# Moving the value-page loads of a paged decode attention from GpSimd's DMA queue to SyncE's

## The chip, the cores and the metric

The kernel runs on one core of one Trainium2 chip. The core has five engines with an instruction stream each: TensorE (PE), VectorE (DVE), ScalarE (ACT), GpSimd (POOL) and SyncE (SP), which here only issues DMAs. DMAs are issued by SP and by POOL. The metric is the device time of one launch in microseconds (us). Three runs of the kernel before gave 1473.05, 1473.21 and 1470.3 us, a median of 1473.05 us.

## The reference

One decoder layer is computed for a prompt (1024 tokens) and for eight sample sequences (4 new tokens each, with 1024 past tokens in a paged cache). The part that matters here is the attention of the sample sequences: each sequence has 8 pages of keys and 8 pages of values, found through a page table.

```python
k_past = cache_k[l, page_table].reshape(b_s, past, N_SUB, HEAD_DIM)
v_past = cache_v[l, page_table].reshape(b_s, past, N_HEADS, 2 * HEAD_DIM)
...
s_past = jnp.einsum('bqhd,bkhd->bhqk', q, k_past, preferred_element_type=jnp.float32) * scale
...
a = _diff_weights(jnp.concatenate([s_past, s_new], axis=-1), lam).astype(v.dtype)
out = (jnp.einsum('bhqk,bkhe->bqhe', a[..., :p_len], v_past, preferred_element_type=jnp.float32)
       + jnp.einsum('bhqk,bkhe->bqhe', a[..., p_len:], v, preferred_element_type=jnp.float32))
```

Around it stand an adaLN modulation, an input projection, the causal attention of the prompt, a short convolution, the output projection with the router, a mixture of 32 experts and a final norm.

## The kernel before

The kernel is written by hand: each engine has its own program, the order in it is the order of the source, and the engines meet through semaphores (`wait_ge`). The stages run one after the other on PE: adaLN, projection of q, k and v, convolution gates, prompt attention (some 500 to 650 us into the span), decode attention (650 to 775 us), output projection and router (782 to 920 us), experts, final combination.

**Decode on PE** (`for g in range(2 * NSEQ + 4)`, line 714). The keys of sequence s come in two halves of four pages; half n = 2s or 2s + 1. Step g of the loop transposes the four pages of half g (line 672), multiplies queries with half g - 1 (line 682), and then, on even steps, brings the weights of sequence g/2 - 2 into transposed form (line 699), on odd steps multiplies the weights with the values of sequence (g - 5)/2 (lines 709 and 710). So the values of sequence s are used in step 2s + 5, and a sequence takes two steps. The last use of values is that of sequence 7 in step 19. Then the outputs are picked together (line 731) and the output projection begins.

**Buffers.** A key half lies in one of three buffers `kseq` (256 KB a page, 1 MB a half), the values of a sequence in one of two buffers `vseq` (8 pages, 2 MB) with the four new rows in `vnew`. The loads of half n wait until PE has transposed half n - 3 (`kp_ps`), those of the values of s until the values of s - 2 have been used (`do_ps`).

**Key loads on SP** (`load_keys`, line 414). For each page SP reads the page number from the table in SBUF into a register (`page_of`, line 355: a TENSOR_LOAD and two register instructions) and then issues the DMA (line 421). SP loads the keys of sequence 0 at the end of the convolution, then waits until the last prompt queries are padded (`qz_done` 8) and issues four small DMAs for the router (lines 426 to 429), and then the keys of sequences 1 to 7. After those of sequence 2 it issues the load of the output projection's weights `wout` (4 MB, line 434), which go where the prompt's keys and values lie.

**Value loads on POOL** (`load_values`, line 1632). POOL reads the page numbers itself and issues the value DMAs (line 1637) in its own queue: sequences 0 and 1 after the blocks i = 2 and i = 4 of the prompt attention, the other six after the prompt attention, each as `do_ps` allows.

**After decode** SP loads the gate rows once all pages are transposed (`kp_ps` 64), and the shift and scale rows once `do_ps` is 8 and the outputs are picked.

Of the kernel before, what the change touches and what calls it, by code (L numbers as in the profile page):

```python
# [19 lines left out]
P = 128  # L20
# [3 lines left out]
NSEQ, LNEW = 8, 4  # L24
# [5 lines left out]
PAGES = 8  # L30
NG, EPG = 4, 8
NE = NG * EPG
# [67 lines left out]
def build(nc, consts, x_prompt, x_sample, cache_k, cache_v, state_conv, page_table, c_prompt, c_sample,  # L100
# [6 lines left out]
    kc = cache_k.rearrange("l n p h d -> (l n) p (h d)")  # L107
# [16 lines left out]
    with ExitStack() as ctx:  # L124
# [228 lines left out]

        def page_of(eng, s, p):
            return eng.value_load(pt_sb[0:1, s * PAGES + p:s * PAGES + p + 1], min_val=0, max_val=kc.shape[0] - 1)

        def lead_of_wout(c):
            return woutH[0][:, c, :] if c < 3 else woutH[1][:, c - 3, :]
        W = S

        @block.sync
        def _(sp):
# [48 lines left out]
            sp.dma_start(pt_sb[:, :], page_table.rearrange("b n -> (b n)").rearrange("(a n) -> a n", a=1)).then_inc(S["page_in"], 16)  # L411
            sp.wait_ge(W["page_in"], 16)

            def load_keys(s):
                for g in range(2):
                    n = 2 * s + g
                    if n >= 3:
                        sp.wait_ge(W["kp_ps"], 4 * (n - 2))
                    for j in range(4):
                        page = page_of(sp, s, 4 * g + j)  # L420
                        sp.dma_start(kseq[n % 3][:, j, :], kc[bass.ds(page, 1)].rearrange("o p c -> p (o c)")).then_inc(S[f"kseq_in{n % 3}"], 16)

            sp.dma_start(pick[:, :, :], consts[:, NKEPT:].rearrange("p (h n) -> p h n", h=HEADS)).then_inc(S["const_in"], 16)
            load_keys(0)
            sp.wait_ge(W["qz_done"], 8)
            sp.dma_start(wrt[:, :, 0:NG], w_router_grp[0].rearrange("(c p) n -> p c n", p=P)).then_inc(S["wout_in"], 16)
            sp.dma_start(wrt[:, :, NG:NG + NE], w_router_exp[0].rearrange("(c p) n -> p c n", p=P)).then_inc(S["wout_in"], 16)
            sp.dma_start(brt[:, 0:NG], b_router_grp[0].partition_broadcast(P)).then_inc(S["wout_in"], 16)
            sp.dma_start(brt[:, NG:NG + NE], b_router_exp[0].partition_broadcast(P)).then_inc(S["wout_in"], 16)
            for s in range(1, NSEQ):  # L430
                load_keys(s)
                if s == 2:
                    sp.wait_ge(W["o_ps"], 32)
                    sp.dma_start(wout[:, :, :], w_out_v).then_inc(S["wout_in"], 16)

            sp.wait_ge(W["kp_ps"], 64)
# [1135 lines left out]
        def _(pool):  # L1572
# [57 lines left out]
            pool.dma_start(cs_out, nc_row[2:18, :]).then_inc(S["nc_out"], 16)  # L1630

            def load_values(s):
                if s >= 2:
                    pool.wait_ge(W["do_ps"], s - 1)
                for p in range(PAGES):
                    page = page_of(pool, s, p)
                    pool.dma_start(vseq[s % 2][:, p, :], vc[bass.ds(page, 1)].rearrange("o p c -> p (o c)")).then_inc(S[f"vseq_in{s % 2}"], 16)
                pool.dma_start(vnew[s % 2][:, :], vs_out[LNEW * s:LNEW * s + LNEW, :]).then_inc(S[f"vseq_in{s % 2}"], 16)

            pool.wait_ge(W["page_in"], 16)  # L1640
            pool.wait_ge(W["kv_out0"], 32 * 5)
            for i in range(8):
# [5 lines left out]
                inverse_root(hrs, hss, P, SUBLN_EPS, S["rstdh_done"])  # L1648
                if i == 2:
                    pool.wait_ge(W["nc_out"], 32)  # L1650
                if i in (2, 4):
                    load_values(i // 2 - 1)
            for s in range(2, NSEQ):
                load_values(s)

# [84 lines left out]
```

## Time and profile before

| | |
|---|---|
| Median of three runs | 1473.05 us |
| The profiled execution's own time | 1473.05 us |
| Its span | 1471.3 us, so 1.75 us lie around it |
| PE busy | 1230.7 us (84%) |
| DVE busy | 766.1 us (52%) |
| ACT busy | 553.9 us (38%) |
| POOL busy | 319.1 us (22%) |
| SP's DMA queue (q1) | 187.07 MB, 35.2% of 16 engines' span |
| POOL's DMA queue (q0) | 43.09 MB, 8.6% |
| Key page loads | 64 of 256 KB, 3.7 us to landing (median) |
| Value page loads | 64 of 256 KB, 3.4 us to landing (median) |
| Mean granted TensorE clock | 0.921 of full speed |

PE is the busiest engine, and 61% of the chain of work that ended last is PE's. A busy share is a mean over stages with different limits; the change touches only the decode stage and what stands around it, so that stage is to be read by itself. In the rows "us" is always microseconds from the start of the span for a start, and microseconds for a duration. Instructions that issue DMAs or load registers are not counted as busy, but they stand in the timelines with the queue's name (SPq) or as POOL rows.

### The profile page before, as it was taken

How to read it: one execution, taken by the hardware profiler on the slowest of the kernel's cores; microseconds unless marked ns; L12 is line 12 of the kernel's file. 1: busy time of each engine (PE TensorE's matmuls, PEld its weight loads, DVE VectorE, ACT ScalarE, POOL GpSimd, SP SyncE). 2: the span in 40 equal slices, each digit the busy share in tenths (PEclk: the TensorE clock that was granted, in tenths of full speed). 3: DMA queues.
4: the chain of work that ended last, by engine and by line, in shares of the span. 5: the costliest groups of instructions: out<-in, count | busy, mean ns of one | idle time of the engine just before them, and what ended most of it. 6: DMA issues, size and time to landing. Idle time of an engine off the chain costs nothing.

```text
span 1471.3 us, 19446 instructions
## 1 busy us (share of the span) xinstructions
PE 1230.7 (84%) x5449; PEld 826.1 (56%) x5450; DVE 766.1 (52%) x1127; ACT 553.9 (38%) x762; POOL 319.1 (22%) x361
## 2 busy tenths in 40 slices
PE   4879999999999679978897998268989899889920
PEld 1324444446666446654545886257777777777710
DVE  4773332111101688744434543848754747888747
ACT  3541101000000356542323222047744647787633
POOL 0020100010000112101330001015642424545324
PEclk9999999999999899998977998569999999999965
DMA  8991200011000201219854113238845857787545
GB/s 257 372 351 66 77 27 29 29 48 44 25 19 0 62 23 50 77 35 343 290 183 154 44 43 117 91 134 314 318 177 204 304 192 299 288 334 295 207 172 185
DMA packets 80780, 230.92 MB, mean 157 GB/s; under 512 B 16309, under 2 KB 28853, under 8 KB 68405
## 3 DMA queue, kind: packets, MB, share of 16 engines
q1 hardware_dynamic: 61152, 187.07, 35.2%
q0 software_dynamic: 19568, 43.09, 8.6%
q8 instruction: 33, 0.54, 0.1%
q14 instruction: 27, 0.22, 0.0%
HBM read 220.54 MB, written 34.21 MB: 173 GB/s over the span
## 4 chain that ended last, share of the span: by engine, by line
PE 61%; DVE 12%; DMA 9%; issue 7%; ACT 5%; DVEq 2%; POOL 2%; SPq 1%; ACTq 1%; POOLq 0%
PE psum L518 22%; PE psum L571 13%; PE psum L599 12%; DMA xg<-h_scratch,gidx 4%; PE psum L617 2%; DMA wada<-in_w_ada_dram 2%; DVE xgL L1522 2%; PE psum L672 2%; PE psum L626 2%; ACT pexp L938 1%; DVEq L338 1%; PE psum L660 1%; PE psum L709 1%; PE psum L805 1%; PE psum L751 1%
## 5 line engine op out<-in xcount | busy, mean ns | idle before, releaser
L571 PE MATMUL psum<-wqkv,hT 128*128 128x512 f32 (+1 forms) x432 | 188.7, 597 | 0.0
L599 PE MATMUL psum<-hT,wcv 128*128 128x352 f32 x576 | 170.9, 459 | 0.0
L1514 DVE TENSOR_TENSOR wguL<-wgu,wguH 128x2048 fp32r<-128x2048 f32 x64 | 146.7, 2294 | 41.6 <-ACT wguH L1056 39.3
L518 PE MATMUL psum<-wguH,xgH 128*128 128x512 f32 x320 | 131.3, 410 | 32.2 <-DVE xgL L1522 32.2
L599 PEld LDWEIGHTS psum<-hT,wcv 128*128 128x128 f32 x576 | 109.3, 190 | 60.6
L571 PEld LDWEIGHTS psum<-wqkv,hT 128*128 128x128 f32 (+1 forms) x432 | 78.2, 183 | 104.0 <-issue 104.0
L1056 ACT CAST wguH<-wgu 128x2048 fp32r<-128x2048 f32 x64 | 120.4, 1911 | 22.1 <-issue 10.0
L518 PE MATMUL psum<-wguH,xgL 128*128 128x512 f32 x320 | 127.1, 397 | 0.0
L518 PE MATMUL psum<-wguL,xgH 128*128 128x512 f32 x320 | 127.0, 397 | 0.0
L617 PE MATMUL psum<-kT,qz 128*128 128x512 f32 (+3 forms) x192 | 76.9, 515 | 19.7 <-ACT pexp L938 18.4
L518 PEld LDWEIGHTS psum<-wguH,xgH 128*128 128x128 f32 x320 | 61.5, 192 | 49.5 <-issue 37.8
L1582 POOL TENSOR_SCALAR small<-small 128x1 f32<-128x1 f32 (+3 forms) x36 | 22.1, 614 | 297.3 <-ACT ajunk L947 103.5
L1518 DVE TENSOR_TENSOR wdnL<-wdn,wdnH 128x2048 fp32r<-128x2048 f32 x32 | 73.2, 2288 | 16.4 <-ACT wdnH L1060 16.4
L1686 POOL COPY sidx<-yidx 128x1 int32 (+1 forms) x40 | 38.1, 952 | 178.9 <-ACT yrow L1081 178.9
L1228 DVE TENSOR_TENSOR cuT<-psum,cg_sb 128x352 f32<-128x352 f32 (+1 forms) x12 | 6.2, 513 | 133.6 <-ACT cg_sb L924 133.6
L1680 POOL DMA_INDIRECT xg<-h_scratch,gidx x40 | 67.1, 1678 | 36.0 <-POOL gidx L1677 33.5
L518 PE MATMUL psum<-wdnH,hidH 128*128 128x512 f32 x160 | 67.7, 423 | 6.9 <-issue 5.1
L1060 ACT CAST wdnH<-wdn 128x2048 fp32r<-128x2048 f32 x32 | 61.0, 1907 | 27.9 <-issue 27.8
L518 PEld LDWEIGHTS psum<-wguH,xgL 128*128 128x128 f32 x320 | 61.5, 192 | 13.5
L518 PEld LDWEIGHTS psum<-wguL,xgH 128*128 128x128 f32 x320 | 61.6, 192 | 11.8
L924 ACT COPY cg_sb<-psum 128x352 f32<-128x352 f32 x12 | 5.4, 452 | 162.2 <-PE psum L599 162.2
L518 PE MATMUL psum<-woutH,mixH 128*128 128x512 f32 (+1 forms) x144 | 59.1, 411 | 7.6 <-DVE mixL L1361 7.6
(274 smaller groups left out, 2306.4 us busy)
## 6 DMA issues: line engine op xcount, KB each, us to landing
wgu<-in_w_gate_dram SPq DMA_DIRECT2D x32, 1024.0 KB, 5.0
wgu<-in_w_up_dram SPq DMA_DIRECT2D x32, 1024.0 KB, 7.6
wdn<-in_w_down_dram SPq DMA_DIRECT2D x32, 1024.0 KB, 7.4
wada<-in_w_ada_dram SPq DMA_DIRECT2D x24, 1024.0 KB, 8.3
kseq<-in_cache_k_dram SPq DMA_DIRECT2D x64, 256.0 KB, 3.7
vseq<-in_cache_v_dram POOLq DMA_DIRECT2D x64, 256.0 KB, 3.4
yg<-y_scratch SPq DMA_DIRECT2D x16, 512.0 KB, 5.2
wqkv<-in_w_in_dram SPq DMA_DIRECT2D x1, 6144.0 KB, 23.8
```

The source lines that it names most:

```text
L518: ins = mm(out, r32(x(c)), r32(w(c)), start=(begin and c == 0 and k == 0), stop=(end and c == chunks - 1 and k == 2))
L571: last = mm(psum[0:n, 2 + j, :], hT[:, c, P * t:P * t + n], wqkv[:, c, AW * j:AW * j + AW], start=(c == 0), stop=(c == DC - 1))
L599: last = mm(psum[:, 3 * (n % 2) + j, 0:TB], wcv[i % 2][:, c, j, :], hT[:, c, TB * tb:TB * tb + TB], start=(c == 0), stop=(c == DC - 1))
L617: last = mm(psum[:, 2 * u + a // 512, 0:b - a], qz[i % 2][:, u, h, :], kT[:, h, a:b], start=True, stop=True)
L626: last = mm(psum[:, 6 + i % 2, P * h:P * h + P], adT[:, kt, :], v_sb[:, kt, P * h:P * h + P], start=(kt == 0), stop=(kt == i))
L672: last = tr(psum[:, 4 + n % 2, P * c:P * c + P], kseq[half % 3][:, n % 4, P * c:P * c + P], ident)
L1056: nc.scalar.copy(r32(wguH[slot][:, g, :, :]), wgu[slot][:, g, :, :]).then_inc(S["wguH_done"], 1)
L1060: nc.scalar.copy(r32(wdnH[slot][:, :, :]), wdn[slot][:, :, :]).then_inc(S["wdnH_done"], 1)
L1514: TT(r32(wguL[slot][:, g, :, :]), wgu[slot][:, g, :, :], wguH[slot][:, g, :, :], ALU.subtract).then_inc(S["wguL_done"], 1)
L1518: TT(r32(wdnL[slot][:, :, :]), wdn[slot][:, :, :], wdnH[slot][:, :, :], ALU.subtract).then_inc(S["wdnL_done"], 1)
L1680: nc.gpsimd.indirect_dma_start(xg[b][:, :], None, h2_dram, bass.IndirectOffsetOnAxis(ap=gidx[b][:, 0:1], axis=0), bounds_check=TOK - 1, oo ...
L1686: nc.gpsimd.tensor_copy(sidx[b][:, :], yidx[:, bass.ds(j, 1)]).then_inc(S["sidx_done"], 1)
```

## The change

The value loads move from POOL's program to SP's. SP issues everything in one order: keys of 0, keys of 1, values of 0, keys of 2, values of 1, `wout` and the four router loads, keys of 3, values of 2, and so on to values of 7. POOL no longer reads the page table. SP takes one more wait ahead of the first keys (`nc_out` 32, two small stores of POOL that read a buffer under `vseq`), and loses the wait for `qz_done` 8. What the loads wait for (`kp_ps`, `do_ps`) is unchanged.

```diff
@@ SP's program
             sp.wait_ge(W["page_in"], 16)
+            sp.wait_ge(W["nc_out"], 32)
+            def page_of(s, p):
+                return sp.value_load(pt_sb[0:1, s * PAGES + p:s * PAGES + p + 1], min_val=0, max_val=kc.shape[0] - 1)
...
+            def load_values(s):
+                if s >= 2:
+                    sp.wait_ge(W["do_ps"], s - 1)
+                for p in range(PAGES):
+                    page = page_of(s, p)
+                    sp.dma_start(vseq[s % 2][:, p, :], vc[bass.ds(page, 1)].rearrange("o p c -> p (o c)")).then_inc(S[f"vseq_in{s % 2}"], 16)
+                sp.dma_start(vnew[s % 2][:, :], vs_out[LNEW * s:LNEW * s + LNEW, :]).then_inc(S[f"vseq_in{s % 2}"], 16)
 
             sp.dma_start(pick[:, :, :], consts[:, NKEPT:].rearrange("p (h n) -> p h n", h=HEADS)).then_inc(S["const_in"], 16)
             load_keys(0)
-            sp.wait_ge(W["qz_done"], 8)
-            sp.dma_start(wrt[:, :, 0:NG], ...)      (and three more: wrt, brt, brt)
-            for s in range(1, NSEQ):
-                load_keys(s)
-                if s == 2:
+            for s in range(NSEQ):
+                if s + 1 < NSEQ:
+                    load_keys(s + 1)
+                load_values(s)
+                if s == 1:
                     sp.wait_ge(W["o_ps"], 32)
                     sp.dma_start(wout[:, :, :], w_out_v).then_inc(S["wout_in"], 16)
+                    sp.dma_start(wrt[:, :, 0:NG], ...)      (and three more: wrt, brt, brt)
@@ POOL's program
-            def load_values(s):
...
-            pool.wait_ge(W["page_in"], 16)
-            pool.wait_ge(W["kv_out0"], 32 * 5)
             for i in range(8):
...
                 inverse_root(hrs, hss, P, SUBLN_EPS, S["rstdh_done"])
-                if i == 2:
-                    pool.wait_ge(W["nc_out"], 32)
-                if i in (2, 4):
-                    load_values(i // 2 - 1)
-            for s in range(2, NSEQ):
-                load_values(s)
```

SP's instructions before, where half 2 of the keys ends and half 3 begins, at the start of decode (`kseq_121`, `kseq_119` are two of the three key buffers, `kp_ps` counts transposed pages):

```order
L421 DMA kseq_121<-in_cache_k_dram 128x512
L355 TENSOR_LOAD pt_sb [waits kp_ps]
L355 ISA x2
L421 ISA
L421 DMA kseq_119<-in_cache_k_dram 128x512
L355 TENSOR_LOAD pt_sb
```

SP's instructions now, where half 3 of the keys ends (`vseq_122` is the value buffer of sequence 0):

```order
L421 DMA kseq_119<-in_cache_k_dram 128x512
L412 TENSOR_LOAD pt_sb
L412 ISA x2
L428 ISA
L428 DMA vseq_122<-in_cache_v_dram 128x512
L412 TENSOR_LOAD pt_sb
L412 ISA x2
```

Half 3 still stands behind the wait for the first four transposed pages; where half 4 followed it, eight value pages follow now, each with its own page-number load.

SP's instructions before, after the keys of sequence 2 (`wout` is the output projection's weights, `o_ps` counts finished prompt blocks):

```order
L421 DMA kseq_121<-in_cache_k_dram 128x512
L434 DMA wout<-in_w_out_dram 128x8x1024 [waits o_ps]
L355 TENSOR_LOAD pt_sb [waits kp_ps]
L355 ISA x2
L421 ISA
L421 DMA kseq_119<-in_cache_k_dram 128x512
L355 TENSOR_LOAD pt_sb
```

SP's instructions now, after the keys of sequence 2 and the values of sequence 1 (`vnew_125` is that sequence's new rows, `wrt` and `brt` the router's weights and biases):

```order
L428 DMA vseq_123<-in_cache_v_dram 128x512
L429 DMA vnew_125<-out_dram 4x512
L439 DMA wout<-in_w_out_dram 128x8x1024 [waits o_ps]
L440 DMA wrt<-in_w_router_grp_dram 128x8x4
L441 DMA wrt<-in_w_router_exp_dram 128x8x32
L442 DMA brt<-in_b_router_grp_dram 128x4
L443 DMA brt<-in_b_router_exp_dram 128x32
L412 TENSOR_LOAD pt_sb [waits kp_ps]
L412 ISA x2
L421 ISA
L421 DMA kseq_119<-in_cache_k_dram 128x512
```

Sixteen value pages and two `vnew` loads now stand ahead of `wout`, and the four router loads stand between `wout` and half 6 of the keys.

## Rows read from the trace of the kernel before

**Rows 1.** Timeline of PE in decode: start, duration, instruction, count, idle before it.

```profile
666.59 1.94 PE L672 MATMUL psum<-cst,kseq 128*128 128x128 f32 x8 [3.10 <-ACT kTh L983]
...
670.33 2.57 PE L672 MATMUL psum<-cst,kseq 128*128 128x128 f32 x12
...
686.07 1.09 PE L672 MATMUL psum<-cst,kseq 128*128 128x128 f32 x8 [0.68 <-DMA kseq<-in_cache_k_dram]
...
696.84 1.89 PE L709 MATMUL psum<-vseq,aTs 128*32 128x512 f32 x16
...
740.60 1.09 PE L672 MATMUL psum<-cst,kseq 128*128 128x128 f32 x8
...
768.88 3.64 PE L709 MATMUL psum<-vseq,aTs 128*32 128x512 f32 x16 [0.45 <-DVE aTs L1331]
```

**Rows 2.** Windows of two steps each: stretch, length, busy time by engine, granted clock, DMA.

```profile
686.07:699.63 13.56, 12.50 (x92) 7.51 (x93) 5.51 (x15) 3.71 (x8) 4.94 (x9) 0.87 0.99 354
...
740.60:754.78 14.18, 12.57 (x94) 7.83 (x93) 5.51 (x15) 5.25 (x10) 4.83 (x9) 0.88 0.65 195
754.78:768.88 14.10, 12.76 (x72) 7.14 (x71) 3.25 (x14) 2.65 (x6) 4.83 (x9) 0.60 0.51 159
```

**Rows 3.** Timeline of SP, 480 to 830 us: start, time from first to last, line, count.

```profile
596.32 0.40 SPq L426 DMA_DIRECT2D wrt<-in_w_router_grp_dram  x1
...
599.19 69.21 SPq L421 DMA_DIRECT2D kseq<-in_cache_k_dram  x16
668.44 0.43 SPq L434 DMA_DIRECT2D wout<-in_w_out_dram  x1
...
751.57 2.92 SPq L319 DMA_DIRECT2D gate_as<-mod_scratch  x8
```

**Rows 4.** Chain of waits, 650 to 700 us: start, duration, what.

```profile
664.78 0.34 SPq L421
...
665.87 0.34 SPq L421
...
673.36 12.67 DMA kseq<-in_cache_k_dram
```

**Rows 5.** Key page DMAs of sequence 0: duration in ns, first and last start in us.

```profile
L421 SPq DMA_DIRECT2D kseq<-in_cache_k_dram x8: 337/338/362, 495.4 to 503.1; - x8
```

**Rows 6.** Key page DMAs of half 3, and their time to landing.

```profile
L421 SPq DMA_DIRECT2D kseq<-in_cache_k_dram x4: 337/338/338, 655.6 to 658.9; - x4
...
DMA to landing us min/median/max: 3.2/3.4/3.5
```

**Rows 7.** Key page DMAs of halves 4 and 5, and their time to landing.

```profile
L421 SPq DMA_DIRECT2D kseq<-in_cache_k_dram x8: 337/338/346, 660.0 to 668.1; - x8
...
DMA to landing us min/median/max: 2.8/3.0/3.4
```

**Rows 8.** Key page DMAs of half 6, right behind wout, and their time to landing.

```profile
L421 SPq DMA_DIRECT2D kseq<-in_cache_k_dram x4: 337/338/757, 669.6 to 673.4; - x4
...
DMA to landing us min/median/max: 12.0/12.8/13.3
```

**Rows 9.** DMA traffic of all queues, 668.4 to 686.1 us.

```profile
DMA packets 2316, 6.54 MB, mean 370 GB/s; under 512 B 153, under 2 KB 153, under 8 KB 2315
...
q1 hardware_dynamic: 2315, 6.53, 98.9%
```

**Rows 10.** Timeline of POOL, 490 to 800 us: start, duration, instruction, idle before it.

```profile
503.90 0.52 POOL L1630 DMA_DIRECT2D out_dram<-nc_row  x1
...
584.83 0.66 POOL L1637 DMA_DIRECT2D vseq<-in_cache_v_dram  x1
...
686.61 0.65 POOL L1637 DMA_DIRECT2D vseq<-in_cache_v_dram  x1 [39.00 <-issue]
...
694.66 0.54 POOL L1637 DMA_DIRECT2D vseq<-in_cache_v_dram  x1 [0.62 <-issue]
```

**Rows 11.** Window of PE: stretch, length, busy, granted clock, DMA share, GB/s.

```profile
668.00:672.00 4.00, 4.00 (x19) 0.50 0.85 270
```

More of the change, by code:

```diff
@@ L352, in r32 @@
             return ap.bitcast(F32R)
-        def page_of(eng, s, p):
-            return eng.value_load(pt_sb[0:1, s * PAGES + p:s * PAGES + p + 1], min_val=0, max_val=kc.shape[0] - 1)
         def lead_of_wout(c):
@@ L419, in load_keys @@
                     for j in range(4):
-                        page = page_of(sp, s, 4 * g + j)
+                        page = page_of(s, 4 * g + j)
                         sp.dma_start(kseq[n % 3][:, j, :], kc[bass.ds(page, 1)].rearrange("o p c -> p (o c)")).then_inc(S[f"kseq_in{n % 3}"], 16)
+            def load_values(s):
[5 more added lines that the diff above has]
+                sp.dma_start(vnew[s % 2][:, :], vs_out[LNEW * s:LNEW * s + LNEW, :]).then_inc(S[f"vseq_in{s % 2}"], 16)
             sp.dma_start(pick[:, :, :], consts[:, NKEPT:].rearrange("p (h n) -> p h n", h=HEADS)).then_inc(S["const_in"], 16)
             load_keys(0)
-            sp.wait_ge(W["qz_done"], 8)
[L426 to L429, printed above, removed]
-            for s in range(1, NSEQ):
-                load_keys(s)
-                if s == 2:
+            for s in range(NSEQ):
[3 more added lines that the diff above has]
+                if s == 1:
                     sp.wait_ge(W["o_ps"], 32)
                     sp.dma_start(wout[:, :, :], w_out_v).then_inc(S["wout_in"], 16)
+                    sp.dma_start(wrt[:, :, 0:NG], w_router_grp[0].rearrange("(c p) n -> p c n", p=P)).then_inc(S["wout_in"], 16)
+                    sp.dma_start(wrt[:, :, NG:NG + NE], w_router_exp[0].rearrange("(c p) n -> p c n", p=P)).then_inc(S["wout_in"], 16)
+                    sp.dma_start(brt[:, 0:NG], b_router_grp[0].partition_broadcast(P)).then_inc(S["wout_in"], 16)
+                    sp.dma_start(brt[:, NG:NG + NE], b_router_exp[0].partition_broadcast(P)).then_inc(S["wout_in"], 16)
             sp.wait_ge(W["kp_ps"], 64)
@@ L1630, in _ @@
             pool.dma_start(cs_out, nc_row[2:18, :]).then_inc(S["nc_out"], 16)
-            def load_values(s):
[L1633 to L1638, printed above, removed]
-            pool.wait_ge(W["page_in"], 16)
-            pool.wait_ge(W["kv_out0"], 32 * 5)
             for i in range(8):
```

## The prediction

> **What bounds the kernel now.** The page puts PE at 84% of the span and on most of the chain that ended last, but the change touches only the decode stage, so I read that stage alone, first PE's timeline, then windows of one sequence each, then SP's and POOL's own rows. PE goes through a sequence (two steps of its loop, here called a pair) in 13.6 to 14.2 us, of which 12.5 are busy [rows 1, 2]: the reader is to see that PE hardly waits, and that where it does (0.68 us ahead of the pages at 686.07) it waited for a key load that stood behind wout [rows 1, 4]. Decode is thus bound by PE, with two queues feeding it side by side: SP sends 8 key pages for a sequence and POOL 8 value pages.
>
> What a page costs its issuing engine is the number on which everything hangs. SP's page DMAs stand 1.10 us apart even in a quiet stretch: 8 pages from 495.4 to 503.1 are 7 steps of 1.10 [rows 5]. The DMA instruction is 0.34 of it [rows 4]; the rest is the load of the page number and the register work behind it, done again for each page. In decode 12 pages go out back to back from 655.6 to 668.1, which is 11 steps of 1.14 us [rows 6, 7]. POOL's is the same size: 8 pages start within 686.61 to 694.66, 7 steps of 1.15 [rows 10]. So before, SP needs 8 x 1.14 = 9.1 us of each 13.6 and POOL 8 x 1.15 = 9.2 us and a vnew. Both fit, because they run beside each other. POOL's first two sequences of values even go out inside prompt attention (the second at 584.83), long before decode [rows 10].
>
> **The change part by part.** *Moved to SP:* 64 value pages and 8 vnew loads, all of them inside decode or right at its edge, since the values of sequence 0 now stand behind half 3 of the keys, and that half waits for the first transposed pages. One sequence then costs SP 16 x 1.14 = 18.24 us, and a vnew adds 0.37 (the eight small row loads of the gates go out in 2.92 us [rows 3]): 18.6 us, against the 13.6 to 14.2 that PE needs. SP becomes the bound, by 4.4 to 5 us a sequence.
>
> Now the order of the queue with these steps, from the row at 658.9 (last page of half 3 [rows 6], nothing ahead of it changes):
> Values of 0 take 8 x 1.14, the last at 668.0. With vnew and four pages, half 4's last is at 668.0 + 0.37 + 4.56 = 673.0, landed 3.0 later [rows 7] at 676.0; PE wanted it at 670.33 [rows 1], so it is already 5.7 us late. Half 5's last is at 677.5, the values of 1 end at 686.6, and wout goes out at 686.6 + 0.38 + 0.37 = 687.4 (before 668.44 [rows 3]). The four router loads add what they took before, from 596.32 to the next page at 599.19, 2.9 us [rows 3]: half 6 goes out from 687.4 + 0.43 + 2.9 = 690.7 to 694.1.
> Half 6 lands behind wout's 4 MB. Before, from wout's issue to that landing went 686.03 - 668.44 = 17.6 us [rows 3, 4], in which the 16 DMA engines moved 6.54 MB at 370 GB/s and were full [rows 9]; the same load gives 687.4 + 17.6 = 705.0, instead of 686.07. The time before wout's issue is made of pages, the time behind it of bytes.
> Half 7 ends at 698.7. The values of 2 go out from 699.8 to 707.8, half 8 ends at 712.7, half 9 at 717.3. The values of 3 wait until those of 1 are used: 705.0 + 13.56 [rows 2] = 718.6, and 0.76 of page preparation stands behind the wait, so 719.4 (1.0 later than SP was free). From here SP is the bound without a gap: values of 4 from 738.0, of 5 from 756.6, and half 14 ends at 756.6 + 7 x 1.14 + 0.37 + 4 x 1.14 = 769.5, landed 3.4 later [rows 6] at 772.9. Its pages were transposed from 740.60 on [rows 1]: 32.3 us later.
> From that point PE has everything: half 15 lands at 774.1 + 3.4, ahead of its step. The values of 7 wait for those of 5 (772.9 + 14.2 = 787.1 [rows 2]), go out from 787.9 to 795.9 and land by 799.3 (3.4, as the keys of [rows 6]); PE reaches them at 772.9 + 28.3 = 801.2 (before 768.88 [rows 1]). So they are covered by 2.0 us. The shift of the end of decode is 32.3 us, at PE's old speed.
>
> *Clock.* Ahead of the pages at 666.59 PE had been idle for 3.10 us, and in 668 to 672 the granted clock was 0.50, that is 1.2 instead of 2.4 GHz [rows 1, 11]; sixteen value products take 1.89 us at the one level and 3.64 at the other [rows 1]. SP-bound pairs leave PE idle for some 4.5 us each, so I expect such a fall in each pair. While SP is the bound PE has that slack to pay with; it costs only where PE's own time is on the path: in the pair from 705.0 to 718.6, and from 772.9 on. Nothing lost is one end. For the other, 12.5 us busy at 0.87 would be some 11 at full clock and, by the ratio of the two value rows (1.93), 21 at half: 7 us more in each of the two pairs at 705 and 773, 14 in all (the pair behind them stood at 0.60 already [rows 2]). I take 2.7 us, nearer to nothing, as before such falls left pairs at 0.87 and 0.88.
>
> *Taken from POOL:* the issue of 64 pages. POOL's rows in prompt attention end long before the next queries are wanted, and in decode it has nothing else to do, so this gives 0 (a gain above 1 us would need a waiter for POOL there, and the only such waits are those of the prompt's head norms, before and after the pages). *Wait for nc_out:* the stores go out at 503.90 [rows 10], so the first keys move from 495.4 to some 508, and PE uses them after 650; 0. *Router loads later:* the first to ask for them is ACT in step 9, which comes after 718.6, with their landing before 705; the 2.9 us of issue are in the sum. Their small packets ahead of half 6 may delay its landing; that costs from 0 up to about the 2.9 us that their issue takes, and I take 0, as these gaps lie in the 17.6 us of full engines anyway. *Gate rows* go out behind the values of 7 at some 796.7 to 800, and the shift rows behind them wait for the picked outputs, after 801; covered, with 0 to 2 us if the cover is gone.
>
> The sum: 32.3 + 2.7 = 35 us on the profiled execution's own 1473.05 us (span 1471.3 and 1.75 around it), which is also the median: 1508 us. Ends of the page step: with the quiet 1.10 the 92 pages from 658.9 to half 14's last save 3.7 us, so +31; with the 1.25 of the stretch full of wout's traffic (669.6 to 673.4, 3 steps [rows 8]) they add 10, so +45.
>
> What the Trainium skill says is weighed here and carries no number above. Rows 4 and 5 show a page taking its issuer 1.10 us, and 256 KB at the 370 GB/s of rows 9 is 0.71 us of transfer. The page "DMA: Bandwidth & Descriptors", section "Issuing engines are not separate DMA queues", holds that starting DMAs on several engines only saves the sequencer's time to initiate them, "which is usually small relative to the DMA itself". The first half the trace bears out (both queues share full engines); the second it does not, as 1.10 is more than 0.71, because of the page-number load. By the rule the change would cost next to nothing, the third rival below.
>
> **The rivals.** *(A) PE at half clock becomes the bound.* If the idle spells keep the clock at 0.50 for whole pairs, the pair's busy time grows to the 21 us worked out above and passes SP's 18.6: four pairs behind wout cost 2.4 us more each, and the one at 773 a few more. For it: 0.60 in 754 to 769 [rows 2]. Against: at full occupancy the row before it stood at 0.88. It would give 1473 + 35 + 12 = 1520 us. *(B) Only part of it shows*, because the two-sequence lead of values and the three key buffers hide more than I reckon, or pages go out closer when no wait stands between them. Against: rows 5 to 7 have no wait within them either. Half the shift, 1490 us. *(C) Nothing changes:* the issue of pages stays under the transfers. It needs a page step of at most (13.6 - 0.37) / 16 = 0.83 us, and no run of pages in the trace goes below 1.10. 1473 us. *(D) Faster.* Its place is the stretch from 668 to 700, where before wout, keys and POOL's values crowded full DMA engines [rows 2, 9]; with one ordered queue the keys that are wanted next go first, and PE's 1.06 us idle of each pair [rows 2] falls away, 8 x 1.06 = 8 us: 1465 us. It decides only below the same step of 0.83 us, and a faster landing of values is worth nothing, since the value products wait for nothing or for DVE [rows 1].
>
> **How the numbers follow.** The forecast, SP as the bound (1500 to 1518), has 0.75; A 0.12, B 0.06, C 0.04, D 0.03. The predicted time is the forecast's, 1508. The range 1498 to 1522 takes in the quiet page step without a clock loss (1502) with room below for a smaller gap at wout, A, and half of the slow page step; it leaves out B, C, D and the far end of the slow step. Measurement tells 0.2% (3 us) from no change: faster is D, 0.03; same is C with nothing of B, 0.04; slower is the rest, 0.93.
>
> **What would show it.** SP's timeline has pages 1.10 to 1.15 us apart without waits from 658.9 on, key halves of a pair some 18.6 us apart, values of 0 first at about 660; wout at 687; PE's waits for kseq (DMA) grow from almost nothing to some 25 to 30 us, in idle spells of 4 to 5 us ahead of each even step; decode's last value product starts at about 801 to 806; everything behind it is shifted by the same and unchanged in length. The value products wait for no DMA. I am wrong if page steps fall under 1 us, if PE's idle names ACT or DVE instead of the key DMA, or if the shift grows behind decode.

## The result and the profile after

The changed kernel takes 1511.08 us (median of 4 runs, 1504.9 to 1517.83) against 1471.67 us (1470.17 to 1473.21) on the same chips: a ratio of 1.0269, with a 95% interval of 1.0221 to 1.0317, so it is slower by 33 to 47 us. The forecast was 1508 us, in a range of 1498 to 1522.

The profiled execution took 1509.24 us, with a span of 1507.4 us, 36.1 us over the span before. Where these lie is read from PE's first and last instruction of each stage. I call "decode" the time from PE's first key-page transposition to its first pick product (line 731 before): 775.1 - 650.9 = 124.2 us before, 816.6 - 647.7 = 168.9 us after, 44.7 us more. The stages ahead of it were 3.2 us shorter, the output projection and routing 1.9, the experts 4.4, and the end 0.9 us longer; none of these holds changed work, and in other profiles of unchanged stages they scatter by as much (below). So the change costs decode some 40 to 45 us. In these two profiles 23.8 us of it arise before PE starts on half 6 (59.0 us after its first transposition, 35.2 before the change), the other 20.8 behind that point.

SP's timeline of the changed kernel from the start of decode on (start, time from the first to the last of the row, line, count). It answers [rows 3] to [rows 8]:

```profile
656.75 8.40 SPq L428 DMA_DIRECT2D vseq<-in_cache_v_dram  x8
665.20 0.37 SPq L429 DMA_DIRECT2D vnew<-out_dram  x1
666.53 8.08 SPq L421 DMA_DIRECT2D kseq<-in_cache_k_dram  x8
675.38 8.95 SPq L428 DMA_DIRECT2D vseq<-in_cache_v_dram  x8
684.37 0.37 SPq L429 DMA_DIRECT2D vnew<-out_dram  x1
684.79 0.40 SPq L439 DMA_DIRECT2D wout<-in_w_out_dram  x1
685.25 0.92 SPq L440 DMA_DIRECT2D wrt<-in_w_router_grp_dram  x1
686.21 9.52 SPq L441 DMA_DIRECT2D wrt<-in_w_router_exp_dram  x1
695.76 2.95 SPq L442 DMA_DIRECT2D brt<-in_b_router_grp_dram  x1
698.76 0.43 SPq L443 DMA_DIRECT2D brt<-in_b_router_exp_dram  x1
700.46 8.08 SPq L421 DMA_DIRECT2D kseq<-in_cache_k_dram  x8
709.32 8.02 SPq L428 DMA_DIRECT2D vseq<-in_cache_v_dram  x8
...
728.36 8.04 SPq L428 DMA_DIRECT2D vseq<-in_cache_v_dram  x8
...
746.61 8.40 SPq L428 DMA_DIRECT2D vseq<-in_cache_v_dram  x8
...
799.94 8.42 SPq L428 DMA_DIRECT2D vseq<-in_cache_v_dram  x8
```

Two things are to be seen. Eight pages take 8.0 to 8.4 us from the first issue to the end of the last (8.95 in one group), and up to the values of 6 nothing stands between the groups but page preparation and a vnew: SP rests only ahead of the values of 7 (799.94), where it waits 6.5 us for PE. The value groups start 18.2 to 19.0 us apart (709.32, 728.36, 746.61). And the router's four loads, which took 2.9 us in the old place up to the next page, 2.1 of them their own [rows 3], hold SP from 685.25 to 699.19, 13.9 us; one instruction alone, the load of 128 KB in pieces of 128 bytes, takes 9.52 us to issue, right behind the 4 MB of wout.

PE's timeline of the changed kernel, the first row of the even steps and the last value products; it answers [rows 1]:

```profile
672.77 4.00 PE L681 MATMUL psum<-cst,kseq 128*128 128x128 f32 x16 [7.13 <-DMA kseq<-in_cache_k_dram]
...
706.70 4.00 PE L681 MATMUL psum<-cst,kseq 128*128 128x128 f32 x16 [18.34 <-DMA kseq<-in_cache_k_dram]
...
725.45 3.71 PE L681 MATMUL psum<-cst,kseq 128*128 128x128 f32 x16 [3.01 <-DMA kseq<-in_cache_k_dram]
...
744.25 4.00 PE L681 MATMUL psum<-cst,kseq 128*128 128x128 f32 x16 [4.14 <-DMA kseq<-in_cache_k_dram]
...
781.27 4.00 PE L681 MATMUL psum<-cst,kseq 128*128 128x128 f32 x16 [4.00 <-DMA kseq<-in_cache_k_dram]
...
811.34 3.49 PE L718 MATMUL psum<-vseq,aTs 128*32 128x512 f32 x16 [3.39 <-issue]
```

The idle spell in front of each even step is a wait for a key DMA; the largest is the 18.34 us at half 6. Where the kernel before had 0.7 us of such waits on PE (2.2 in its second profile, e11), the changed kernel's list of waits has (total, times, longest):

```profile
PE psum L681 <- DMA kseq<-in_cache_k_dram: 39.2, 6, 18.3
```

Windows of the changed kernel in the same stretches (columns as in [rows 2]):

```profile
706.70:725.45 18.75, 14.99 (x92) 8.84 (x92) 5.51 (x15) 4.30 (x9) 0.00 (x0) 0.76 0.76 224
725.45:744.25 18.80, 14.21 (x93) 8.83 (x93) 5.51 (x15) 5.35 (x10) 0.00 (x0) 0.78 0.76 227
...
781.27:798.97 17.70, 16.69 (x93) 9.09 (x93) 5.52 (x15) 3.71 (x8) 0.00 (x0) 0.64 0.57 171
798.97:811.34 12.37, 8.10 (x72) 4.91 (x72) 6.20 (x16) 2.65 (x6) 0.00 (x0) 0.85 0.62 194
```

A pair takes 18.3 to 18.8 us instead of 13.6 to 14.2, and with 76% the DMA engines have room left, where before they were at 99% in the pair at 686.07 and PE hardly waited. So full DMA engines are not what bounds these pairs; e4 tests it.

### The profile page after: what moved, and what is told of

The parts are those of the page before. It is cut to its first block, busy times and chain, and to the rows that moved or that the text cites. A ratio compares the mean times of both kernels' runs of the same rounds, so it can differ in the third digit from the quotient of the medians.

```text
span 1507.4 us, 19444 instructions
## 1 busy us (share of the span) xinstructions
PE 1230.2 (82%) x5449; PEld 825.6 (55%) x5450; DVE 765.7 (51%) x1127; ACT 554.9 (37%) x762; POOL 282.1 (19%) x289
## 4 chain that ended last, share of the span: by engine, by line
PE 56%; DVE 11%; issue 8%; DMA 7%; SPq 7%; ACT 5%; DVEq 2%; POOL 2%; ACTq 1%; POOLq 0%
PE psum L527 21%; PE psum L580 12%; PE psum L608 11%; DMA xg<-h_scratch,gidx 3%; SPq L412 3%; PE psum L626 2%; DMA wada<-in_w_ada_dram 2%; DVE xgL L1531 2%; DVEq L338 2%; PE psum L635 2%; ACT pexp L947 1%; SPq L428 1%; SPq L421 1%; PE psum L669 1%; PE psum L760 1%
## 5 line engine op out<-in xcount | busy, mean ns | idle before, releaser
L580 PEld LDWEIGHTS psum<-wqkv,hT 128*128 128x128 f32 (+1 forms) x432 | 78.0, 182 | 103.0 <-issue 103.0
L1065 ACT CAST wguH<-wgu 128x2048 fp32r<-128x2048 f32 x64 | 120.8, 1911 | 19.4 <-issue 10.3
L626 PE MATMUL psum<-kT,qz 128*128 128x512 f32 (+3 forms) x192 | 77.7, 520 | 19.5 <-ACT pexp L947 18.2
L681 PE MATMUL psum<-cst,kseq 128*128 128x128 f32 x256 | 54.0, 376 | 45.6 <-DMA kseq<-in_cache_k_dram 39.2
L681 PEld LDWEIGHTS psum<-cst,kseq 128*128 128x128 f32 x256 | 40.8, 191 | 60.9 <-DMA kseq<-in_cache_k_dram 45.2
L1322 DVE COPY kTh<-psum 128x512 f32<-128x512 f32 x32 | 22.1, 692 | 94.8 <-PE psum L681 94.8
L527 PEld LDWEIGHTS psum<-wguH,xgL 128*128 128x128 f32 x320 | 61.1, 191 | 13.4
```

The costliest lines, as they stand in the source:

```text
L527: ins = mm(out, r32(x(c)), r32(w(c)), start=(begin and c == 0 and k == 0), stop=(end and c == chunks - 1 and k == 2))
L580: last = mm(psum[0:n, 2 + j, :], hT[:, c, P * t:P * t + n], wqkv[:, c, AW * j:AW * j + AW], start=(c == 0), stop=(c == DC - 1))
L626: last = mm(psum[:, 2 * u + a // 512, 0:b - a], qz[i % 2][:, u, h, :], kT[:, h, a:b], start=True, stop=True)
L681: last = tr(psum[:, 4 + n % 2, P * c:P * c + P], kseq[half % 3][:, n % 4, P * c:P * c + P], ident)
L1065: nc.scalar.copy(r32(wguH[slot][:, g, :, :]), wgu[slot][:, g, :, :]).then_inc(S["wguH_done"], 1)
```

## The experiments

The theory (T1) is that SP's issue time is the bound: the steps of the pages, and a hold of the router loads behind wout that the prediction did not have. The rival (T2) takes a different form in each experiment: mostly, that bytes in a single queue are what costs. Decode's length from the profile is the sharp measure here, since the kernel before ranged over 1461 to 1482 us in these sessions. It comes from one profile for each kernel: in e3, e6 and e7 the profiled execution was 3 to 5 us longer than the median of its kernel's runs, so their decode may be that much too long. The ratio of e9 rests on two runs, the others on four or ten. The second column splits decode at PE's first transposition of half 6. This is all of them:

| | decode, us | up to half 6 + from there, us | ratio to before (95%) |
|---|---|---|---|
| before; once more (e11) | 124.2; 126.1 | 35.2 + 89.1; 35.7 + 90.4 | 1 |
| changed; once more (e12) | 168.9; 166.5 | 59.0 + 109.9; 58.1 + 108.4 | 1.0269 (1.0221 to 1.0317) |
| e1 router loads early | 153.5 | 52.8 + 100.7 | 1.0182 (1.0144 to 1.0219) |
| e2 before, router loads behind wout | 131.0 | 39.9 + 91.2 | 1.0049 (1.0016 to 1.0081) |
| e3 before, extra reads on SP | 144.0 | 53.1 + 90.9 | 1.0077 (1.0051 to 1.0103) |
| e4 e1 with fixed value pages | 134.5 | 45.6 + 89.0 | 1.0064 (1.0034 to 1.0093) |
| e5 router loads ahead of wout | 159.7 | 56.7 + 103.0 | 1.0201 (1.0157 to 1.0244) |
| e6 e1 with values of 0 and 1 early | 142.8 | 34.6 + 108.3 | 1.0073 (1.0043 to 1.0103) |
| e7 e1, four numbers a read | 143.6 | 49.7 + 93.9 | 1.0093 (1.0070 to 1.0117) |
| e8 e6 and e7 together | 128.8 | 34.3 + 94.6 | 1.0016 (0.9987 to 1.0046) |
| e9 half of the values on POOL | 145.3 | 49.1 + 96.2 | 1.0155 (1.0101 to 1.0209) |
| e10 before, four numbers a read | 126.2 | 34.5 + 91.7 | 0.9999 (0.9977 to 1.0022) |

### The router loads (e1, e2, e5)

e1 puts the four loads of the changed kernel back where they were:

```diff
             load_keys(0)
+            sp.wait_ge(W["qz_done"], 8)
+            sp.dma_start(wrt[:, :, 0:NG], ...)      (and three more)
             for s in range(NSEQ):
...
                     sp.dma_start(wout[:, :, :], w_out_v).then_inc(S["wout_in"], 16)
-                    sp.dma_start(wrt[:, :, 0:NG], ...)      (and three more)
```

> The changed kernel, with the four router loads back where they were, behind the wait for the last padded queries and ahead of half 2 of the keys. Theory T1: SP's issue time is the bound, in two parts, 16 pages of 1.10 us a sequence, and a stall of the router loads' issue behind wout (13.9 us from 685.25 to 699.19 where 2.9 were reckoned). Then the stall goes: half 6 goes out right behind wout and lands with the end of wout's bytes, about 17 us after wout's issue instead of 22, SP is ahead by some 10 us from there on, and the whole ends 8 to 11 us below the changed kernel, at 1.019 to 1.022 of the kernel before. Theory T2: the single queue is the bound by its bytes (everything behind 4 MB of wout), and the router loads only waited for them; then half 6 still lands when it did, and nothing is gained (1.026 to 1.028).

Decode fell from 168.9 and 166.5 to 153.5 us, 14.2 us under their mean. The whole was expected 8 to 11 us lower, at 1.019 to 1.022, and came to 1.0182. T2 falls in this form: the bytes in the queue are the same, and 1.026 lies outside the interval. The wait for `qz_done`, which comes back with the loads, is off the path, as the keys behind it go out at 592 us. SP's timeline in e1, with wout and half 6 one page step apart again:

```profile
690.12 0.39 SPq L444 DMA_DIRECT2D wout<-in_w_out_dram  x1
691.81 8.08 SPq L421 DMA_DIRECT2D kseq<-in_cache_k_dram  x8
```

PE waits 14.03 us for half 6 instead of 18.34, and SP is 13.7 us further on behind it: the values of 3 go out 67.0 us after the first transposition instead of 80.7.

e2 does this one part alone: in the kernel before, the four loads move to right behind wout and the values stay on POOL.

```diff
-            sp.wait_ge(W["qz_done"], 8)
-            sp.dma_start(wrt[:, :, 0:NG], ...)      (and three more)
             for s in range(1, NSEQ):
                 load_keys(s)
                 if s == 2:
                     sp.wait_ge(W["o_ps"], 32)
                     sp.dma_start(wout[:, :, :], w_out_v).then_inc(S["wout_in"], 16)
+                    sp.dma_start(wrt[:, :, 0:NG], ...)      (and three more)
```

> The kernel before, with only the four router loads moved to right behind wout; the values stay on POOL. T1: SP is held for some 10 to 14 us behind wout, so half 6 goes out at about 682 instead of 669.6 and lands at about 686 to 688, half 7 behind it; PE's wait for half 6 grows from 0.7 to about 3 us and half 7 is late by 1 to 2 us: the kernel is 2 to 6 us slower (1.001 to 1.004). T2: nothing, since half 6 had to wait for wout's bytes in any case.

SP's timeline in e2:

```profile
669.25 0.43 SPq L430 DMA_DIRECT2D wout<-in_w_out_dram  x1
669.72 0.58 SPq L431 DMA_DIRECT2D wrt<-in_w_router_grp_dram  x1
670.35 9.57 SPq L432 DMA_DIRECT2D wrt<-in_w_router_exp_dram  x1
679.96 3.50 SPq L433 DMA_DIRECT2D brt<-in_b_router_grp_dram  x1
683.50 0.43 SPq L434 DMA_DIRECT2D brt<-in_b_router_exp_dram  x1
684.70 4.78 SPq L421 DMA_DIRECT2D kseq<-in_cache_k_dram  x5
```

The hold is the same 14.2 us, without a single value page in the queue. With SP otherwise at 9 us of work a pair it costs little: PE waits 5.34 us for half 6 (about 3 was expected), decode is 131.0 us (4.9 to 6.8 more) and the ratio 1.0049, 2.4 to 12 us by its interval. T2 said nothing would change, and 1 lies outside the interval. The same hold costs 14 us where SP is the bound.

e5 swaps the order in the changed kernel:

```diff
+                    sp.dma_start(wrt[:, :, 0:NG], ...)      (and three more)
                     sp.dma_start(wout[:, :, :], w_out_v).then_inc(S["wout_in"], 16)
-                    sp.dma_start(wrt[:, :, 0:NG], ...)      (and three more)
```

> The changed kernel with one swap: the four router loads go out directly ahead of wout instead of directly behind it. Decode is measured from PE's first key-page transposition to its first pick product: 124.2 us in the kernel before, 168.9 in the changed one, 153.5 in e1_router_early. T1 (the issue of DMAs made of small pieces is held up only while a big transfer fills the queue ahead of them): the four are issued in some 3 to 5 us, wout that much later, and decode takes 155 to 159 us. T2 (they cost their 14 us wherever they stand in decode): 168 to 170 us.

SP's timeline in e5:

```profile
688.38 0.58 SPq L440 DMA_DIRECT2D wrt<-in_w_router_exp_dram  x1
689.00 1.06 SPq L441 DMA_DIRECT2D brt<-in_b_router_grp_dram  x1
690.10 0.43 SPq L442 DMA_DIRECT2D brt<-in_b_router_exp_dram  x1
690.58 0.43 SPq L443 DMA_DIRECT2D wout<-in_w_out_dram  x1
```

The same instruction issues in 0.58 us, directly ahead of wout, and in 9.52 us directly behind it. Decode took 159.7 us, just over the 155 to 159 expected: the order behind a large transfer, and not their place in decode, makes most of SP's hold (13.9 us against 2.6 here). Of the 14.2 us that decode loses by these loads the order is 8.0, the mean of the changed kernel less e5. The other 6.2 (e5 less e1) stay with their place in decode, and that is more than SP's 2.6 us of issue; what makes up the rest was not looked into.

### The page step (e3, e4, e7, e10)

e3 gives the kernel before nothing but SP's time: 13 reads of page numbers for a sequence, used for nothing.

```diff
+            def read_numbers(s):
+                for p in range(13):
+                    page_of(sp, s, p)
             for s in range(1, NSEQ):
                 load_keys(s)
+                read_numbers(s - 1)
```

> The kernel before, with 13 more page-number reads for each of sequences 0 to 6 on SP, behind the keys of the next sequence, whose numbers are used for nothing; no DMA is moved. Each read with its register work is the 0.76 us of a page step that is not its DMA, so SP needs 8 x 1.10 + 13 x 0.76 = 18.7 us a sequence, as the changed kernel does. T1: decode is bound by SP and grows by some 28 to 34 us, from 1.019 to 1.024 of the kernel before, with PE waiting for key DMAs that land 3 us after they are issued. T2 (bytes in one queue, not issue time): within 0.3% of the kernel before.

Decode grew to 144.0 us, 18 to 20 us over the kernel before, with every DMA on the queue that it had; T2 says nothing would change. The size expected was 28 to 34, and the chain of waits in e3 shows why (start, duration, what):

```profile
661.46 0.28 SPq L355
661.77 0.15 SPq L355
...
662.02 0.26 SPq L355
...
662.57 0.27 SPq L355
```

A read alone takes 0.55 us from start to start and not 0.76: the other 0.2 belongs to the address work of the page's DMA. So SP needed 8.8 + 13 x 0.57 = 16.2 us a sequence (the key groups start at 722.8, 738.7 and 755.4), not 18.7. Where the growth lies is shown by PE's timeline in e3, at halves 6, 12 and 14:

```profile
706.20 4.00 PE L677 MATMUL psum<-cst,kseq 128*128 128x128 f32 x16 [15.41 <-DMA kseq<-in_cache_k_dram]
...
748.42 1.09 PE L677 MATMUL psum<-cst,kseq 128*128 128x128 f32 x8 [0.50 <-DMA kseq<-in_cache_k_dram]
...
763.32 1.09 PE L677 MATMUL psum<-cst,kseq 128*128 128x128 f32 x8 [1.21 <-DMA kseq<-in_cache_k_dram]
```

Almost all of it, 17.4 to 17.9 us, is there before half 6: the 26 reads ahead of wout send it out 31.8 us after the first transposition instead of 17.6, and the landing adds 3.7 (see e9). From half 6 on decode takes 90.9 us, as in the kernel before (89.1 and 90.4). So e3 shows what SP's time costs ahead of wout; that SP bounds the pairs behind it is shown by e4, e6 and e7, not by e3. The profiled execution also took longer in stages that the edit doesn't touch (experts 431.5 us against 428.9) and was the longest of its ten runs, so for the whole the interval of the ratio is the better guide: 7.5 to 15 us, below the 1.019 to 1.024 expected and above T2's 1.003.

e4 is e1 without the read for the value pages. It leaves out the lookup of the values in the page table: it takes pages 8s to 8s + 7.

```diff
-                    page = page_of(s, p)
-                    sp.dma_start(vseq[s % 2][:, p, :], vc[bass.ds(page, 1)]...)
+                    page = s * PAGES + p
+                    sp.dma_start(vseq[s % 2][:, p, :], vc[page:page + 1]...)
```

> As e1_router_early, but the value pages are taken at page numbers that are known when the program is written (8s to 8s + 7), so the table is not read for the values; the values are thus not the right sequence's. All 64 value DMAs stay on SP's queue, with all their bytes. T1: a value page costs SP about 0.38 us instead of 1.10, a sequence 8 x 1.10 + 8 x 0.38 + 0.4 = 12.2 us, below PE's 13.6, so decode is PE's again and only the late start of the values and the queue behind wout are left: 0 to 8 us over the kernel before (1.000 to 1.005). T2: the bytes are in the one queue as before, so it stays at 1.018 or more.

Decode fell by 19.0 us, to 134.5 us, with the same bytes in the same queue. SP's timeline and SP's waits in e4:

```profile
723.23 3.75 SPq L428 DMA_DIRECT2D vseq<-in_cache_v_dram  x8
...
737.43 4.04 SPq L428 DMA_DIRECT2D vseq<-in_cache_v_dram  x8
```

```profile
SPq L428 <- PE psum L720: 15.5, 4, 9.6
```

Eight value pages now go out in 3.75 us instead of 8.4, the groups stand 14.2 us apart, which is PE's pace, and SP waits for PE again (15.5 us in 4 waits, 4.6 in 2 in e1). What is left over before, 8.4 to 10.3 us, was expected as 0 to 8. It comes at the start, as PE's row of half 6 shows:

```profile
696.06 3.66 PE L682 MATMUL psum<-cst,kseq 128*128 128x128 f32 x16 [9.85 <-DMA kseq<-in_cache_k_dram]
```

Wout goes out 27.1 us after the first transposition instead of 17.6, and half 6 is reached after 45.6 us instead of 35.2. From there on decode takes 89.0 us, as before the change (89.1 and 90.4), with all value pages in SP's queue. The edit takes away the read and the address work on its number together: a value page costs 0.49 us instead of 1.10, of which the read is 0.55 by e3.

e7 and e10 read four page numbers with one load. In e7 for all pages of e1, in e10 for the keys of the kernel before:

```diff
-                    for j in range(4):
-                        page = page_of(s, 4 * g + j)
+                    pages = pages_of(s, 4 * g)          (one load, four registers)
+                    for j in range(4):
+                        page = pages[j]
```

> e1_router_early, but SP reads the numbers of four pages in one load (48 loads where there were 128 minus those of sequence 0's keys, and the register work of each page kept). In e3 a read with its register work took 0.57 us, of which the load was 0.27; one in four of these stays, so a page costs some 0.85 to 0.90 us and a sequence about 14.2 us, near PE's 13.6 to 14.2. T1: decode 134 to 142 us, most of the 19 us that fixed numbers saved (134.5). T2 (the number read is not what costs, but the DMA instruction's dependence on a register): the step stays at 1.10 and decode at 153.

> The kernel before with four page numbers a read on SP's keys; values on POOL. T1: SP has 9 us of work in each 13.6, so a cheaper page step is worth nothing there; half 4 may land a little earlier, and half 6 still waits for wout's bytes. Decode 122 to 125 us, the whole within 0.3% of the kernel before. If it is over 3 us shorter, SP was on the path before the change as well.

e7's decode is 143.6 us, 9.9 below e1, a little over the 134 to 142 expected. SP's timeline in e7:

```profile
734.87 5.31 SPq L432 DMA_DIRECT2D vseq<-in_cache_v_dram  x8
740.23 0.37 SPq L433 DMA_DIRECT2D vnew<-out_dram  x1
742.35 5.69 SPq L423 DMA_DIRECT2D kseq<-in_cache_k_dram  x8
...
750.05 5.98 SPq L432 DMA_DIRECT2D vseq<-in_cache_v_dram  x8
```

Eight pages take 5.3 to 6 us, but the next group starts 2.1 us behind the vnew (1.3 in e1), as the register work of four pages now stands ahead of the first. A sequence costs 15.2 us, still over PE's 13.6 to 14.2. In e10 the cheaper step brought nothing (126.2 us where 122 to 125 was expected, ratio 0.9999): before the change SP's step was off the path.

### The start of decode (e6, e8) and the split (e9)

e6 issues the values of 0 and 1 from SP inside prompt attention, as POOL had (`load_keys` takes the halves that it loads):

```diff
             load_keys(0)
...
+            load_values(0)
+            load_values(1)
+            load_keys(1, (0,))
+            load_keys(1, (1,))
-            for s in range(NSEQ):
+            for s in range(1, NSEQ):
                 if s + 1 < NSEQ:
                     load_keys(s + 1)
-                load_values(s)
+                if s >= 2:
+                    load_values(s)
```

> e1_router_early with the values of sequences 0 and 1 issued by SP ahead of half 2 of the keys, inside prompt attention, as POOL did. T1: SP's 16 page steps and two vnew loads (18.4 us) leave the start of decode, wout goes out as early as before (some 18 us after the first transposition), half 6 waits no longer than before, and from there SP needs 18.4 us a sequence while PE needs 13.6; the values of 2 have PE's use of 0 to wait for. Decode 138 to 144 us, so 10 to 15 us less than in e1. T2 (start-up does not matter, SP's total is spread over decode anyway): 150 us or more.

> e6 and e7 together: router loads early, values of 0 and 1 early, four page numbers a read; all 64 value pages stay in SP's queue with their bytes. T1: nothing of the change's cost is left but the small excess of a page step over what PE allows: decode 124 to 130 us, and the whole within 0.4% of the kernel before. If decode stays above 135 us, something of the single queue itself costs that neither T1's parts nor the runs so far show.

e6 took 142.8 us, 10.7 less than e1, as T1 expected: wout goes out at 668.27, 17.3 us after the first transposition, and PE does not wait for half 6 (34.6 us, 35.2 before). Its pairs are still 18.7 us, and from half 6 on it takes 108.3 us, as the changed kernel does. e8 has both edits, and with all 64 value pages in SP's queue decode is back at 128.8 us (124 to 130 expected), 2.7 to 4.6 over the kernel before, the whole at 1.0016 (0.9987 to 1.0046). SP's timeline in e8, with groups 15 us apart:

```profile
716.42 5.31 SPq L432 DMA_DIRECT2D vseq<-in_cache_v_dram  x8
...
731.38 6.02 SPq L432 DMA_DIRECT2D vseq<-in_cache_v_dram  x8
...
746.47 5.67 SPq L432 DMA_DIRECT2D vseq<-in_cache_v_dram  x8
```

e9 is the kernel before with the values of 1, 3, 5 and 7 moved to SP, behind the keys of 2, 4 and 6 and at the end.

```diff
             for s in range(1, NSEQ):
                 load_keys(s)
...
+                if s in (2, 4, 6):
+                    load_values(s - 1)
...
+            load_values(7)
...
@@ POOL's program
-                if i in (2, 4):
-                    load_values(i // 2 - 1)
-            for s in range(2, NSEQ):
+                if i == 2:
+                    load_values(0)
+            for s in range(2, NSEQ, 2):
                 load_values(s)
```

> The kernel before with half the move: the values of sequences 1, 3, 5 and 7 go out on SP, in the places where the changed kernel has them, those of 0, 2, 4 and 6 stay on POOL, and the router loads stay early. Two sequences now cost SP 24 pages, 26.4 us and two vnew, against PE's 27.4 to 28. T1 (SP's issue time): SP just keeps up, and only the values of 1 ahead of wout are paid, some 8 to 9 us: decode (first key transposition to first pick product, 124.2 us before, 153.5 with all values on SP) 128 to 135 us. If the cost went with the number of pages on SP without a threshold, half of e1's 29.3 us would be there, about 139 us.

This expectation missed: 145.3 us, not 128 to 135, though SP has only 26 us of issue for two sequences. PE's timeline and SP's waits in e9:

```profile
698.00 3.77 PE L685 MATMUL psum<-cst,kseq 128*128 128x128 f32 x16 [16.18 <-DMA kseq<-in_cache_k_dram]
...
728.09 3.45 PE L685 MATMUL psum<-cst,kseq 128*128 128x128 f32 x16 [2.78 <-DMA kseq<-in_cache_k_dram]
...
760.08 4.00 PE L685 MATMUL psum<-cst,kseq 128*128 128x128 f32 x16 [3.20 <-DMA kseq<-in_cache_k_dram]
```

```profile
SPq L355 <- PE psum L723: 23.7, 3, 14.5
```

SP stands 23.7 us in three waits for PE's use of values. The longest, 14.5, is ahead of the values of 7, with no keys behind it. The other two, 9.2 us together, are ahead of the values of 3 and 5; the keys of 5 and 7 stand behind them in SP's program and go out in one burst with them, and PE then waits 2.78 and 3.20 us for those keys. So the mean rate of a queue in order does not say whether it keeps up. The larger part is again half 6, 13.4 to 13.9 us: wout goes out 9.2 us later than before, as the expectation had it, and from there to half 6 it takes 22.3 us instead of 17.6. The traces show what fills that time. From 675.7 to 698.0 us the DMA engines moved 8.30 MB at 372 GB/s, 2.11 of them POOL's values of 2 (issued from 683.05 to 691.41), where before 6.54 MB at 370 GB/s went through in 17.6 us, none of them POOL's [rows 9]. e3 has the same: 7.79 MB at 366 GB/s in 21.3 us, 2.11 of them POOL's. With a late wout the values of the other queue go out beside it and take their share of full engines. No run tried this alone.

### The scatter (e11, e12)

> The kernel before once more with a profile, to see how far one profile's stages scatter. Decode 123 to 126 us; the stages ahead of it and behind it may differ by 3 to 5 us each.

> The changed kernel once more with a profile. T1: the router loads are held behind wout again for 13 to 15 us, and decode takes 165 to 172 us. If the hold is much shorter this time and decode with it, the spread of its times (1504.9 to 1517.8) comes from there.

Before once more: 1474.06 us, decode 126.1. Changed once more: 1512.4 us, decode 166.5, with the router loads holding SP from 687.83 to 701.57, 13.7 us. The hold and decode repeat to 2 us; the first use of wqkv moved between 110.4 and 115.7 us over all profiles, and the experts (PE's first to last transposition of gathered rows) between 424.4 and 431.5. The 8.6 us by which the whole grew less than decode are of the size of this scatter. Whether the experts are a bit shorter for a reason in the changed kernel (424.5 and 425.3 against 428.9 and 428.2 us) stays open: the other kernels with all values on SP have 424.4 to 427.5, and e10, with them on POOL, has 426.3.

## Why the prediction was right, and which of its terms was not

The direction and the cause, SP's issue time, were right. That 1508 came so near to 1511 is in part luck: decode was forecast at +35 and grew by 42.5 us (means of two profiles each), and a shorter rest of the kernel hid the difference. By its steps, measured from PE's first transposition (650.9 before, 647.7 after):

- **Page step and pair.** Predicted 1.14 us and 18.6 us; measured 1.10 (8.08 less one DMA over 7 steps) and 18.8, 18.8, 18.3, 18.7. The quiet value was the right one in full decode too, and single held DMAs (1.26 us instead of 0.34 in the group at 675.38) made up the rest. e4 shows what the read and its address work are worth for the value pages: 19.0 us. The ends of the sum (+31, +45) ran over 92 pages; 24 of them, between wout and the values of 3, were behind a wait in the same sum, so the quiet step would have saved some 2.7 us and not 3.7.
- **Half 4 and wout.** Half 4 was reckoned at 25.1 us after the first transposition and reached PE at 25.1; wout's issue at 36.5, measured 37.1.
- **The router loads: the term that failed.** "The four router loads add what they took before, ... 2.9 us" was priced from a stretch in which the queue was nearly empty [rows 3]. Behind wout SP was held by them for 13.9 us, 15.2 up to the next page, and the values of 3 left SP 80.7 us after the first transposition instead of 68.5. e1 and e2 show that it is this term: 14.2 us in decode, and the same hold alone in the kernel before. The only sign of it in the rows was small: of the four key pages behind wout one took 757 ns to issue instead of 337 [rows 8]. The loads were priced by their issue in a free queue; the delay that I did weigh for them, that of their packets ahead of half 6 (0 to 2.9 us, taken as 0), was the smaller question. Why small pieces are held behind a large transfer no run shows.
- **Half 6.** Predicted 54.1 us, 17.6 behind wout's issue, as before; measured 59.0, or 21.9 behind it. Wout's bytes were no longer the wait: wout had landed 13.4 us after its issue, at 698.2, and half 6 went out only from 700.46, when SP's hold was over. In e1, without the hold, half 6 comes after 52.8 us, 16.4 behind wout.
- **PE's waits for keys.** Predicted some 25 to 30 us in spells of 4 to 5; measured 39.2, of which 18.34 at half 6 and 7.13 at half 4, and 2.6 to 4.1 in the pairs.
- **Clock.** Predicted 2.7 us. The granted clock was 0.76 to 0.79 in the four pairs from 706.70 on and 0.64 in that at 781.27, and PE's work on the path was 15.7 us instead of 13.56 in the pair at 706.70 and 17.7 instead of 14.2 in that at 781.27, 5.7 us more; but the last pair ran at 0.85 where it had been at 0.60, and took 12.4 us of which 3.39 were a wait, 5.1 us less work. Together near 1 us. Rival A (PE at half clock as the bound) did not come.
- **The cover over the values of 7.** Predicted: covered by 2.0 us. It was gone: PE waited 3.39 us, since the last pair was the faster one. The row names no DMA as releaser, but the last of these pages went out at 808.0 us, and with the 2.9 us that a key page takes to land in the median that is the end of the wait. "The value products wait for no DMA" missed by this one.
- **The other stages.** Predicted as unchanged; 8.6 us shorter in this profile, within their scatter. With the router term at 13.9 instead of 2.9 the sum would have been +46, against 42.5 to 44.7 measured in decode; the other steps were within a few us.

The third rival (C, with the rule of the Trainium skill, page "DMA: Bandwidth & Descriptors", section "Issuing engines are not separate DMA queues", that what is saved is the sequencer's time, "usually small relative to the DMA itself") did not come. The first half agrees with the trace of the kernel before, in which both queues use the same engines: from 686.1 to 700 us SP's queue took 56% of the 16 engines' time and POOL's 42% (the stretch of [rows 9] holds only SP's). The second half differs for pages of 256 KB behind a number read from a table: 1.10 us of issue against 0.71 of transfer. In e4 the step of 0.49 us is the smaller one, and there the single queue cost nothing to be measured from half 6 on.

By parts, the 42.5 us of decode are the router hold, 14.2 (mean of the changed kernel less e1), the reads of page numbers for the values, 19.0 (e1 less e4), and the values of 0 and 1 ahead of wout, 9.3 (e4 less the mean of before; e6, with the full page step, measured 10.7). The parts depend on the order in which they are taken: e8 is 24.7 us below e1, more than e6's 10.7 and e7's 9.9 together.

## What to carry to other kernels

Before DMAs are moved to one queue, multiply the pages by the whole step of the issuing engine (register load, address work and DMA instruction, here 1.10 us for 256 KB) and set it against the consumer's pace for the same pages. Here loads made of many small pieces were better ahead of the large transfer than behind it (8.0 us), and best in an earlier stage that does not wait for the queue (14.2). A wait in a queue in order also holds what stands behind it and may be needed sooner, as in e9.

## What the runs showed of the hardware

- The issue of one DMA of 128 KB in 128-byte pieces took SP 0.58 us in a free queue and 9.4 to 9.6 us right behind 4 MB in the same queue (three profiles of two kernels), and held all that stood behind it. Key pages of 2 KB a partition behind the same transfer mostly still issued in 0.34 us at 1.10 us a page [rows 8]; at e7's faster step the eight behind wout took 9.6 us instead of 5.3 to 5.9.
- A register load from SBUF on SP takes 0.27 us, 0.55 to 0.57 with its range check; one load for four numbers takes eight pages from 8.1 to 5.3 us from the first issue on.
- DMAs of two queues share the engines: a queue's 4 MB and the pages behind it took 21.3 and 22.3 us instead of 17.6 where 2.11 MB of the other queue went out beside them, at the same 366 to 372 GB/s.
